# SSD scan run between the pieces of the input projection, attention in six parts between the pieces of the output projection

## The diff under test

1. The scan's TensorE work is cut into chunks that stand behind input pieces 6 to 15 (`between_in`). The pieces' order is now convolution, z, keys and values, queries. The projections use two PSUM banks instead of four; the segments use banks 4 and 5 in turn, transposed states and outputs 6 and 7.
2. Attention runs in six parts of 8 context heads or 4 latent heads (`PARTS`), two score banks and two transpose banks, between the half pieces of the output projection (`between_out`). Tile t of the projection waits for its own normalised tile (`yssd`) or part (`yatt`).
3. All 24 `ada` steps stand between input pieces (`ADA_EVEN`), none in the output projection; the eight loads move on SyncE with them. The experts' first loads wait for the last scores instead of the last attention product.
4. z's silu is one activation over all of z. Keys are written twice behind GpSimd's U products. The caches are stored behind piece 11 instead of 7.
5. Router, both layers: logits tile by tile for both streams; the transposes of `hT` stand ahead of the zeroing; `DISP` is written for experts 0 and 1 first; `DISW` and its transposes move behind the first pair's gate and up products.
6. `norm` on ScalarE waits for `set_up` only in norm 0.

```diff
-        ADA_BANK = (5, 6, 7, 3, 5, 6)
+        ADA_BANK = (5, 3, 3, 3, 5, 6)
+        ADA_EVEN = (1, 1, 1, 1, 2, 2, 2, 2, 2, 1, 1, 2, 2, 2, 1, 1)
...
+        PARTS = ((0, 0, 8), (1, 0, 4), (1, 4, 4), (0, 8, 8), (1, 8, 4), (1, 12, 4))
+        PARTS_FOR = (2, 2, 3, 3, 5, 5, 6, 6)
...
-                        sp.wait_ge(*((S("gy_raw"), 2) if l else (S("att_raw"), 3)))
+                        sp.wait_ge(*((S("gy_raw"), 2) if l else (S("scores"), len(PARTS))))
...
+                        elif t < KT:
+                            pe.wait_ge(S("yssd"), t + 1)
+                        else:
+                            pe.wait_ge(S("yatt"), PARTS_FOR[t - KT])
                         for m in range(KT):
+                            if l == 0 and t == 0 and m == 6:
+                                pe.wait_ge(S("rope"), 2)
...
+                def segments(s, d):
+                    pe.wait_ge(S("U_ready"), 2 * s + d + 1)
+                    for w in range(1 + s):
+                        for q in range(4):
+                            unit = (8 + 8 * d if s else 4 * d) + 4 * w + q
+                            if unit < 2:
+                                pe.wait_ge(S("tok_copied"), 5)
+                            elif unit in (8, 9):
+                                pe.wait_ge(S("st_copied"), unit - 5)
+                            else:
+                                pe.wait_ge(S("seg_exp"), unit - 1)
+                            mm(pe, ps[:, 4 + unit % 2, :], C(ONES) if w else C(LT if d else GT),
+                               U[:, q * 512:(q + 1) * 512], True, True).then_inc(S("seg_raw"), 1)
+                            if (s, d) == (0, 1):
+                                old_state(q)
...
+                def between_in(j):
+                    if j == 2:
+                        step_sizes()
+                    elif j == 6:
+                        pe.wait_ge(S("dt_abs"), 1)
+                        ada_turn(1)
+                        tokens()
+                        to_end()
+                    elif j == 7:
+                        c_times_b(0)
+                        segments(0, 0)
+                    elif j == 8:
+                        segments(0, 1)
+                    elif j == 9:
+                        states()
+                        outputs(0)
+                        c_times_b(1)
+                        segments(1, 0)
+                    elif j == 10:
+                        segments(1, 1)
+                    elif j == 11:
+                        pe.wait_ge(S("cbm"), 2)
+                        ada_turn(2)
+                    elif j == 12:
+                        outputs(1)
+                        keys()
+                    elif j == 14:
+                        y_squares()
+                        rotate_low()
+                    elif j == 15:
+                        rotate_high()
+                        scores(0)
+
+                def between_out(t):
+                    if t % 2 and t // 2 < len(PARTS):
+                        turn_probs(t // 2)
+                        if t // 2 + 1 < len(PARTS):
+                            scores(t // 2 + 1)
+                    elif t and t % 2 == 0 and t // 2 <= len(PARTS):
+                        attend(t // 2 - 1)
...
-                act.wait_ge(S("set_up"), 1)
+                if i == 0:
+                    act.wait_ge(S("set_up"), 1)
                 act.wait_ge(S("ss"), i + 1)
...
+                spread_out(0, 2).then_inc(S("disp"), 1)
+                spread_out(2, NE).then_inc(S("disp"), 1)
```

More of the change, by code:

```diff
@@ new lines, in old_state, with states @@
+                def old_state(g):
+                    pe.wait_ge(S("h0_in"), 32)
+                    pe.wait_ge(*((S("h0_copied"), g - 1) if g >= 2 else (S("tok_copied"), 5)))
+                    for k in range(4):
+                        last = turn(ps[:, 6 + g % 2, k * P:(k + 1) * P], W(2)[:, (4 * g + k) * P:(4 * g + k + 1) * P])
+                    last.then_inc(S("h0_turned"), 1)
+                def states():
+                    pe.wait_ge(S("xw_ready"), 1)
+                    for q in range(4):
+                        pe.wait_ge(*((S("st_copied"), q - 1) if q >= 2 else (S("seg_exp"), 8)))
+                        for i in range(4 * q, 4 * q + 4):
@@ L624, in even, with turn_probs, attend @@
-                    pe.wait_ge(S("pT_low"), 2 * (g + 1))
-                    pe.wait_ge(S("pT_high"), 2 * (g + 1))
+                def turn_probs(n):
+                    pe.wait_ge(S("probs"), n + 1)
+                    pe.wait_ge(*((S("yatt"), n) if n else (S("ada_copied"), 4)))
+                    for i in range(8):
+                        last = turn(ps[:, 2 + i // 4, (i % 4) * P:(i % 4 + 1) * P], PROB[:, i * P:(i + 1) * P])
+                    last.then_inc(S("probs_turned"), 1)
+                def attend(n):
+                    s, h0, nh = PARTS[n]
+                    pe.wait_ge(S("pT_low"), n + 1)
+                    pe.wait_ge(S("pT_high"), n + 1)
@@ new lines, in segments @@
+                def segments(s, d):
+                    for w in range(1 + s):
+                        for q in range(4):
+                            unit = (8 + 8 * d if s else 4 * d) + 4 * w + q
+                            act.wait_ge(S("seg_raw"), unit + 1)
+                            act.activation(W(2 * w + d)[:, q * 512:(q + 1) * 512], ps[:, 4 + unit % 2, :], ACT.Exp).then_inc(S("seg_exp"), 1)
+                            if (s, d) == (0, 1):
+                                act.wait_ge(S("h0_turned"), q + 1)
+                                act.activation(yaf[:, q * 512:(q + 1) * 512], ps[:, 6 + q % 2, :], ACT.Copy).then_inc(S("h0_copied"), 1)
@@ L1110, in pair @@
                     act.activation(SIL, ps[:, 2, :], ACT.Silu).then_inc(S("sil"), 1)
+                    if first:
+                        for q in range(4):
+                            act.wait_ge(S("ct_raw"), 4 * l + q + 1)
+                            act.activation(W(0)[:, q * 512:(q + 1) * 512], ps[:, q % 2, :], ACT.Copy).then_inc(S("ct"), 1)
                     if not final:
@@ L1285, in even, with decayed @@
                     dve.wait_ge(S("cbm"), s + 1)
-                    for d in range(2):
-                        dve.wait_ge(S("seg_exp"), (8 + 8 * d + 4) if s else 4 * (d + 1))
+                def decayed(s, d):
+                    dve.wait_ge(S("seg_exp"), (8 + 8 * d + 4) if s else 4 * (d + 1))
+                    for g in range(2):
+                        m = W(d)[:, g * D:(g + 1) * D].rearrange("p (h t) -> p h t", h=8)
+                        last = tt(m, m, tiny[:, CBM + 256 * d + P * g:CBM + 256 * d + P * g + P][:, None, :].broadcast_to([P, 8, P]), ALU.mult)
+                        if s or (d, g) != (1, 1):
+                            step(last)
+                    if s:
+                        dve.wait_ge(S("seg_exp"), 8 + 8 * d + 8)
@@ L1292, in even @@
+                            if (d, g) != (1, 1):
                                 step(last)
[L1293 to L1299 removed]
@@ new lines, in even @@
+                dve.wait_ge(S("te_exp"), 1)
+                for d in range(2):
+                    last = tt(by_head(W(3)[:, d * D:(d + 1) * D]), by_head(W(4)[:, d * D:(d + 1) * D]),
+                              tiny[:, TE + 16 * d:TE + 16 * d + 16][:, :, None].broadcast_to([P, HEADS, HP]), ALU.mult)
+                    if d == 0:
+                        step(last)
+                last.then_inc(S("xw_ready"), 1)
+                masked(0)
+                decayed(0, 0)
+                decayed(0, 1)
@@ new lines, in even @@
+                dve.wait_ge(S("y_raw"), 1)
+                steps_times_x(1)
+                skipped(0)
+                masked(1)
+                decayed(1, 0)
+                decayed(1, 1)
+                ada_done(2)
+                gated(0)
+                skipped(1)
+                gated(1)
+                dve.wait_ge(S("rotated"), 1)
+                step(roped(KR, KTL.rearrange("p (k t) -> p k t", k=4), ps[:, 4, :], 4))
+                roped(QR[:, 0:512], qT[:, 0:4, tk(1)], ps[:, 5, :], 4).then_inc(S("rope"), 1)
@@ L1532, in moe @@
                 hg(l * PAIRS + 1)
+                dve.wait_ge(S("disp"), 3 * l + 2)
+                for s in range(NS):
+                    last = tt(DISW[:, s * D:(s + 1) * D].rearrange("p (e c) -> p e c", e=NE), DISP[:, s * D:(s + 1) * D].rearrange("p (e c) -> p e c", e=NE),
+                              tiny[:, CMB + 16 * s:CMB + 16 * s + 16][:, :, None].broadcast_to([P, NE, CAP]), ALU.mult)
+                    if s == 0:
+                        step(last)
+                last.then_inc(S("disp"), 1)
                 pair(0, first=True)
```

572 lines of the change are left out of this document (256 added, 316 removed).

## The computation

```python
def even_mixer(h, ...):                       # layer 0
    z, xbc, dtr, q, k, v = jnp.split(h @ w_in, EVEN_SPLITS, axis=-1)
    y_ssd = ssd_mixer(z, xbc, dtr, ...)       # conv, silu, scan both ways, * silu(z), rms_norm
    y_att = attention(q, k, v, sink)          # latent stream: rope, cached keys too
    return concatenate([y_ssd, y_att]) @ w_out

def ssd_scan(x, dt, A, Bm, Cm, h0):           # one chunk of 128
    decay = exp(where(causal, a_cs[l] - a_cs[s], -inf))
    y_diag = einsum('lsg,lsgr,sgrp->lgrp', C @ B.T, decay, x * dt)
    chunk_states = einsum(Bm, exp(a_cs[-1] - a_cs), x * dt)
    y_off = einsum(Cm, exp(a_cs), h0)

def layer(x):
    m = silu(cond) @ w_ada + b                # six vectors: shift, scale, gate, twice
    x = x + m[2] * mixer(modulate(x, norm_mix_w, m[0], m[1]))
    x = x + m[5] * hier_moe(modulate(x, norm_ffn_w, m[3], m[4]))
```

## Where the time went without the edit

| | us |
|---|---|
| median of three runs | 1174.02 |
| profiled execution | 1171.89 |
| its span | 1170.1 |
| TensorE busy | 1031.0 (88%) |
| VectorE, ScalarE, GpSimd busy | 270.3, 196.4, 33.5 |
| mean granted TensorE clock | 0.921 |
| HBM traffic | 302.84 MB, mean 259 GB/s |

### One profiled run, no edit

One profiled execution on the slowest core, in us unless ns is written; L12 is line 12 of the kernel. 1 busy time (PEld: TensorE's weight loads), 2 busy tenths in 40 slices (PEclk: granted clock), 3 DMA queues, 4 the chain that ended last, 5 costly groups with the idle time before them and its releaser, 6 DMA issues.

```text
span 1170.1 us, 12918 instructions
## 1 busy us (share of the span) xinstructions
PE 1031.0 (88%) x5319; PEld 654.3 (56%) x5319; DVE 270.3 (23%) x531; ACT 196.4 (17%) x393; POOL 33.5 (3%) x34
## 2 busy tenths in 40 slices
PE   5899997654699799999998799967897999999995
PEld 2677774434576654444444477746885544444433
DVE  3451006644201600001000400046045210000003
ACT  2111124242101310000000300140103210000002
POOL 1401002100000000000000000000000000000000
PEclk9899999966899699999999899986597899999998
DMA  9987771000267369999999288821126399999980
GB/s 373 340 287 249 268 264 60 1 0 1 99 238 288 166 258 422 421 421 422 422 423 400 78 285 289 280 80 37 71 109 252 142 423 421 422 422 422 421 341 37
DMA packets 75521, 302.84 MB, mean 259 GB/s; under 512 B 5261, under 2 KB 40855, under 8 KB 44759
## 3 DMA queue, kind: packets, MB, share of 16 engines
q1 hardware_dynamic: 67664, 295.85, 64.5%
q10 hardware_dynamic: 7047, 5.56, 1.5%
q0 software_dynamic: 768, 0.83, 0.3%
HBM read 298.81 MB, written 3.41 MB: 258 GB/s over the span
## 4 chain that ended last, share of the span: by engine, by line
PE 79%; DVE 8%; DMA 6%; ACT 3%; issue 2%; POOL 1%; POOLq 0%; DVEq 0%; SPq 0%; ACTq 0%
PE ps L256 76%; PE ps L409 3%; DMA ring<-in_w_up_exp_dram 2%; DMA ring<-in_w_in_even_dram 2%; DMA ring<-in_w_ada_dram 2%; ACT wide L1024 1%; POOL mix L398 1%; DVE rstd L1196 1%; DVE tiny L1337 1%; DVE wide L1508 0%; DVE wide L1506 0%; DVE mix L1311 0%; DVE wide L1362 0%; ACT L937 0%; DVE wide L1357 0%
## 5 line engine op out<-in xcount | busy, mean ns | idle before, releaser
L256 PE MATMUL ps<-ring,wide 128*64 128x512 f32 x768 | 171.4, 594 | 1.9 <-ACT wide L1114 1.5
L256 PE MATMUL ps<-mix,wide 128*64 128x512 f32 x768 | 168.0, 592 | 0.0
L256 PE MATMUL ps<-hT,ring 128*128 128x256 f32 x640 | 147.3, 389 | 2.8 <-DMA ring<-in_w_in_even_dram 1.5
L256 PEld LDWEIGHTS ps<-hT,ring 128*128 128x128 f32 x640 | 122.8, 194 | 32.9 <-ACT mix L964 6.7
L256 PEld LDWEIGHTS ps<-mix,wide 128*64 128x64 f32 x768 | 55.0, 137 | 108.8 <-issue 108.8
L256 PEld LDWEIGHTS ps<-ring,wide 128*64 128x64 f32 x768 | 54.0, 137 | 107.7 <-issue 105.8
L256 PE MATMUL ps<-wide 128*128 (+4 forms) x512 | 85.7, 336 | 7.7 <-DVE wide L1297 3.3
L256 PE MATMUL ps<-mix,ring 128*128 128x256 f32 x384 | 85.3, 381 | 1.6 <-DVE mix L1441 1.6
L256 PEld LDWEIGHTS ps<-wide 128*128 128x128 f32 (+1 forms) x512 | 73.1, 188 | 17.1 <-DVE wide L1297 4.1
L256 PEld LDWEIGHTS ps<-mix,ring 128*128 128x128 f32 x384 | 72.2, 190 | 18.2 <-issue 8.7
L256 PEld LDWEIGHTS ps<-wide,xtok 128*128 128x128 f32 x512 | 62.6, 203 | 17.8 <-issue 11.4
(11 more groups left out here) (234 smaller groups left out, 817.4 us busy)
## 6 DMA issues: line engine op xcount, KB each, us to landing
mix<-in_w_gate_exp_dram SPq DMA_DIRECT2D x64, 1024.0 KB, 14.5
ring<-in_w_up_exp_dram SPq DMA_DIRECT2D x64, 1024.0 KB, 17.8
ring<-in_w_ada_dram SPq DMA_DIRECT2D x48, 1024.0 KB, 7.4
ring<-in_w_down_exp_dram SPq DMA_DIRECT2D x32, 1024.0 KB, 12.7
mix<-in_w_down_exp_dram SPq DMA_DIRECT2D x32, 1024.0 KB, 14.7
ring<-in_w_in_even_dram SPq DMA_DIRECT2D x16, 1024.0 KB, 6.2
ring<-in_w_in_odd_dram SPq DMA_DIRECT2D x12, 1024.0 KB, 7.7
ring<-in_w_out_even_dram SPq DMA_DIRECT2D x8, 1024.0 KB, 5.4
```

The source lines that it names most:

```text
L256: return pe.matmul(out, lhsT, rhs, start=first, stop=last, skip_group_check=shared)
```

## Timing with the edit

| | before | after |
|---|---|---|
| median of the runs, us | 1173.03 (4 runs) | 1090.67 (4 runs) |
| profiled execution, us | 1171.89 | 1090.57 |
| its span, us | 1170.1 | 1088.7 |
| output projection ends at | 372.68 | 303.94 |
| first gate product of layer 0 | 415.17 | 338.81 |

A forecast was written before the change was run, and what follows sets the result against it. TensorE's order was taken to bound the kernel, leaving it waiting in scan and attention. Stage -65.7, square roots -2.4 and router -5.5 sum to -73.6 from 1171.9, 1098.3; plus 2.1 for the median, 1100 us, range 1090 to 1119.

The forecast's parts named there:

- Terms 1 to 3: Scan and attention between the projections: 136.4 us stage goes, 66.4 of TensorE work returns, 4.3 still waits: -65.7 us.
- The two-bank charge of 0.1 a segment: Scan segments alternating in two PSUM banks: handoffs charged 0.1 us each, 2.4 in all, bounds 0 and 0.6 each.
- The first attention part's wait: Before the first transposed probabilities, not covered by other work: 1.9 us of waiting, between 0 and 8.8.
- the signs: Expected trace: TensorE at 9.9 or 10.0 of 10 us from 50 to about 305 us, DMA share about 0.8 mid-projections.
- Term 4: Norms 1, 2 and 4: the square-root table load follows the last square, 0.8 us sooner each, -2.4 us.
- Term 5: Router: first gate product sooner, part given back in pair 0; -3.1 us in layer 0, -2.4 in layer 1, -5.5 together.
- Cancelling pieces: Projections: 16 input pieces, 8 output pieces (7.1 us each) and 24 adaLN steps (1.0 each) cost the same before and after.
- The clock in the chunks: Rival: TensorE's clock falls behind each of 21 scan chunks between pieces, 1.7 us a fall, giving 1136 us; chance 0.11.
- Attention's chain as the bound: Rival: VectorE or ScalarE bounds attention, queueing adds 4.5 us and each part lacks 3, giving 1118 us; chance 0.12.
- late DMA: Rival: eight dense places in the projections move only 300 GB/s, each lacks 1.4 us, giving 1111 us; chance 0.05.
- Slower: Rival: small waits in every chunk hold the projections' clock at 0.50, up to 1270 us; chance 0.02.
- a gain handed on: Rival: the experts' end hangs on loads issued earlier, so an earlier start gains nothing, about 1174 us; chance 0.01.

The follow-up runs named there:

- the two runs without cover: Changed kernel with attention's six parts run ahead of the output projection: 1131.33 us; changed kernel with the scan in one block behind projection piece 9: 1111.57 us.

## Review

### Why the prediction held, and where it was short

Between the two profiled executions 81.3 us were gained where 73.6 were forecast. Of the 7.7 more, 3.0 lie in the stage, 4.2 in the router, 0.5 in the norms and the rest. The forecast of 1100 also held 2.1 for the median above the profiled execution, which was so in the kernel before; in the changed kernel the two are 0.1 apart. That part of the miss is an accident and no step of the reasoning.

**Terms 1 to 3, the stage.** Predicted -65.7, measured -68.74 (372.68 to 303.94). That the waits lie under pieces was right in every place named: U, masks, keys, squares and five of six parts show no gap, and the two runs without cover put back 39.6 and 19.8 us. The 3.0 us more are sizes. The two-bank charge of 0.1 a segment measured 0.04 (7.38 against 7.03 for eight): 2.4 was 1.1. The first attention part's wait, taken at 1.9, was 0.76. And a row I had put at nothing: two `ada` steps in a row cost 1.86 instead of twice 1.00, eight times, 1.1 us. Together 3.6; some 0.6 went the other way, in no single row. Of the signs, TensorE is busy in 120.00 of 120.00 us from 80 to 200, as said, while the DMA share there is 0.66 and not 0.8.

**Term 4, square roots.** Predicted -2.4. From the mean's start to the next matmul the three norms are 0.81, 0.73 and 0.73 shorter than in the kernel before, 2.3; the run with the wait put back 2.9 by medians and 3.0 by rows. The difference is the mean's clock: in the kernel before it took 5.21 in norms 2 and 4, in the run with the wait 5.41 and 5.75, and there the load comes on top of the longer mean. The step "0.8 in norms 1, 2 and 4" is right for the kernel before. No row shows a drain behind the load here either: the square root begins 0.02 after it ends.

**Term 5, router.** Predicted -5.5, measured 7.5 to 8.6 by putting the old order back and 9.7 between the two profiles. This is the mis-sized term. In layer 0 the last scatter moved by 73.74, which is 68.74 of the stage, 0.78 of the norm and 4.2, for 3.1 forecast; the run with the old order says 2.8. The first gate product follows the output projection by 34.9 us, for 37. Errors cancel ahead of the ranks, which start 1.5 later for 1.4 forecast, counted from the logits: these end 1.1 sooner than forecast, and the zeroing takes 5.68 for 4.3. The gather took 3.84 where the middle, 5.1, was taken. What it gives back in pair 0 measured 3.2 against 3.0. Layer 1 was "with nothing to give up to a load, -2.4" (by the terms of layer 0 it would have been 2.6) and brought 5.2 by that run and 5.5 by the traces (80.23 at the last scatter, 74.74 at the logits). There nothing cancels: the ranks start 1.0 sooner and not 1.4 later, for the logits gain the same 1.1 and the zeroing takes 3.62 for 4.3.

So two steps failed. The logits were to end 0.5 sooner, tile by tile, and ended 1.6 sooner in both layers (7.01 us for 8.58, at clock 0.50 before and after): the last tile of `hT` is written 4.5 us behind their start, and only 2.3 us of them are left behind it where 3.9 were. And both layers were priced by rows of layer 0, in an execution whose low clock had fallen on its gather (6.41; the same order gives 5.21 in the run with the old router, and 5.47 in layer 1 of the kernel before's own trace): one execution's clock in one row was taken for that row's price.

**Cancelling pieces.** The claim that pieces and steps cancel held (7.17 and 7.07 a piece; 7.17 and once 7.07 before), bar the paired steps.

**The rivals.** The clock in the chunks: refuted. TensorE's clock is 0.98 from 32 to 236 us and 1.00 behind it; its slow pieces are the first (9.62) and the one behind the step sizes (8.84), as before. No piece behind a chunk of the scan or of attention is slow. The Trainium skill ("TensorE: Matmul & The Clock Gate", A second HAM failure mode: psum-queue depth-cycling) has the clock go back and forth where cycling through banks opens gaps; here two banks in turn opened none. In the run of the scan in one block there were gaps, but U on GpSimd made them and not the banks: behind one of 4.57 the segments took 8.92. Attention's chain as the bound, and late DMA: no such wait in the list of waits, though the landing time of the input pieces rose to 8.6 us a load, within their place. Slower, and a gain handed on: neither; the experts, from the first gate product to the end of the last scatter, take 230.4 us where they took 227.8; the 2.6 more are what the router gives back, and the rest begins earlier.

### What to carry to other kernels

A chain of short steps on other engines can be covered when dense matmuls of another stage stand in its waits. What this gains is the waits (about seven tenths in both halves here) and the clock that TensorE's idle time had cost (the rest). In what remains, a step removed from TensorE's path can gain nothing if that opens an idle place elsewhere, as the zeroing did here: list TensorE's gaps after the move, and fill them before judging. Price a row from several executions if its clock differs from that of its neighbours.

### What the runs showed that was not expected

The same code pays the low clock level in different rows from execution to execution: the piece behind the step sizes took 7.15 to 9.72 us, the layer 0 zeroing 3.62 to 5.84, the layer 0 gather 3.84 to 5.47, and where that zeroing was quick the gather was slow. Moving the zeroing off the path gained 0.4 us by medians, and adding ten clearing matmuls a layer that compute nothing new (20 records), with the step sizes split, gained 7.8 more. The version that does more work is the shorter one: by the profiles its two routers are 6.2 us shorter together, as much as the ranks (1.29 each for 2.31) and the gathers (3.84 each for 5.21 and 6.60) gave by running at 2.4 GHz throughout, and the piece behind the step sizes is 2.6 shorter.
